# Moving two of eight 4 MB cache copies to the end of the program

**Profiler page.** The page is one execution under the profiler, slowest core; times in us unless marked ns, Lnnn a source line. Parts: engine busy times, 40 slices in busy tenths (PEclk is TensorE's granted clock), DMA queues, the critical chain, the costliest instruction groups (busy, mean ns, idle before and its releaser), DMA issues.

```text
span 1361.9 us, 15599 instructions
## 1 busy us (share of the span) xinstructions
PE 1319.8 (97%) x6603; PEld 673.5 (49%) x6603; DVE 371.6 (27%) x524; ACT 214.3 (16%) x394; POOL 25.3 (2%) x50
## 2 busy tenths in 40 slices
PE   9999999999999999999999999999999999999987
PEld 7787888888853333333333343333333333233336
DVE  3078734211331212222121111212212121221223
ACT  3312145332020110111100011000010000010021
POOL 0000121000000000000000000000000000000000
PEclk9999999999999999999998999999999999999999
DMA  9999999999968999999999999999999999999970
GB/s 389 358 305 382 344 390 380 302 325 390 404 253 352 428 426 428 427 428 430 425 429 429 426 429 427 427 427 428 427 429 429 427 429 429 427 429 428 427 302 33
DMA packets 50040, 531.26 MB, mean 390 GB/s; under 512 B 5373, under 2 KB 5885, under 8 KB 20997
## 3 DMA queue, kind: packets, MB, share of 16 engines
q1 hardware_dynamic: 34500, 470.43, 82.8%
q10 hardware_dynamic: 13841, 54.68, 11.3%
q0 software_dynamic: 1648, 5.39, 1.2%
HBM read 525.10 MB, written 59.00 MB: 429 GB/s over the span
## 4 chain that ended last, share of the span: by engine, by line
PE 73%; DMA 19%; issue 3%; ACT 2%; DVE 1%; POOL 0%; SPq 0%; ACTq 0%; DVEq 0%
PE PS L898 37%; DMA ring<-in_wexp 15%; PE PS L601 12%; PE PS L914 4%; PE PS L953 3%; PE PS L797 3%; DMA Zb<-in_w_ple_gate 2%; PE PS L1086 2%; PE PS L820 2%; PE PS L935 2%; PE PS L905 1%; ACT Zb L1311 1%; DMA ring<-in_kt 1%; PE PS L689 1%; PE PS L618 1%
## 5 line engine op out<-in xcount | busy, mean ns | idle before, releaser
L898 PE MATMUL PS<-ring,Zb 128*64 128x512 f32 x2304 | 513.5, 597 | 11.6 <-DMA ring<-in_wexp 10.4
L898 PEld LDWEIGHTS PS<-ring,Zb 128*64 128x64 f32 x2304 | 160.6, 137 | 324.7 <-issue 296.3
L601 PE MATMUL PS<-HL,ring 128*128 128x264 f32 x1024 | 232.2, 386 | 0.0
L601 PEld LDWEIGHTS PS<-HL,ring 128*128 128x128 f32 x1024 | 193.1, 190 | 32.7 <-issue 0.4
L1678 DVE COPY attT<-PS 64x512 f32<-64x512 f32 x32 | 21.9, 684 | 325.1 <-PE PS L898 325.1
L1319 ACT ACTIVATE Zb<-Zb 128x512 f32<-128x512 f32 x32 | 20.2, 630 | 447.8 <-DVE Zb L1658 447.8
L898 PE MATMUL PS<-Zb 128*64 128x512 f32 x376 | 85.4, 595 | 2.5 <-DMA Zb<-in_wexp 2.5
L898 PE MATMUL PS<-HL,Zb 128*64 128x512 f32 x368 | 83.4, 595 | 2.7 <-DMA HL<-in_wexp 2.5
L1648 DVE TENSOR_TENSOR xc<-xc,PS 128x528 f32<-128x528 f32 x64 | 44.9, 701 | 108.8 <-PE PS L953 106.8
L953 PE MATMUL PS<-Zb,attT 128*128 128x264 f32 x240 | 71.6, 419 | 0.0
L1311 ACT ACTIVATE Zb<-PS 128x512 f32<-128x512 f32 x32 | 19.1, 597 | 326.3 <-PE PS L920 326.3
(11 more groups left out here) (264 smaller groups left out, 890.2 us busy)
## 6 DMA issues: line engine op xcount, KB each, us to landing
ring<-in_wexp SPq DMA_DIRECT2D x144, 2048.0 KB, 25.6
Zb<-in_wexp SPq DMA_DIRECT2D x23, 2048.0 KB, 25.8
HL<-in_wexp SPq DMA_DIRECT2D x23, 2048.0 KB, 27.0
ring<-in_win SPq DMA_DIRECT2D x16, 2048.0 KB, 13.5
out_kvs<-in_cache ACTq DMA_DIRECT2D x8, 4032.0 KB
out_kvs<-in_cache ACTq DMA_DIRECT2D x8, 1984.0 KB
ring<-in_kt SPq DMA_DIRECT2D x2, 2048.0 KB, 16.8
ring<-in_vt SPq DMA_DIRECT2D x2, 2048.0 KB, 14.2
```

What stands on the lines that cost most here:

```text
L601: last = mm(PS[:, z_bank(n), 0:T], w[:, k, t * P:(t + 1) * P], hT[:, k, :], start=(k == 0), stop=(k == KT - 1))
L898: last = mm(PS[CAP * h:CAP * (h + 1), bank, :], src[:, k, f:f + CAP], part(k, h) if alone else w[:, k, h * CH:(h + 1) * CH], start=(not se ...
```

**Old kernel.**

- median of 3 runs: 1362.63 us (1361.59 to 1363.42)
- profiled execution: 1363.77 us, span 1361.9 us
- TensorE busy: 1319.8 us (97%)
- ScalarE busy: 214.3 us (16%)
- moved by DMA: 531.26 MB, mean 390 GB/s
- of it by ScalarE's queue (q10): 54.68 MB
- expert weights, each load: 2048 KB, 25.6 us from issue to landing
- cache copies, third group: 8 of 4032 KB
- last matmul of the gate ends: about 1354 us

**Computes.**

```python
def attend_sample(q, k, v, caches):
    for g, (window, dil) in enumerate(GROUPS):      # windows 128, 512, 1024 rows here
        k_all = jnp.concatenate([cache[:, :, 0], k[:, :, sl]], axis=1)
        v_all = jnp.concatenate([cache[:, :, 1], v[:, :, sl]], axis=1)
        ...
        news.append(jnp.stack([k_all[:, -wb:], v_all[:, -wb:]], axis=2))
...
x = x + merged @ w_out
x = x + moe(rmsnorm(x, g_ffn), ...)                 # 32 experts, top 4, 12 MB of weights each
x = x + sigmoid(rmsnorm(x, g_ple) @ w_ple_gate) * (ple @ w_ple)
```

**Patch.** Two calls of `shift` on ScalarE move to the last stage, behind the root of the last normalisation and a wait for the gate's weights.

```diff
                 if it in (2, 4):
                     both(it // 2 + 5)
-                if it == 6:
-                    shift(act, 2, 6)
             act.wait_ge(S.z_evac, NZ)
             A(Z[:, ZGA:ZGA + KT, :], Z[:, ZGA:ZGA + KT, :], ACT.Sigmoid).then_inc(S.sig_z, 1)
-            shift(act, 2, 7)
             for g in range(NG):
                 shift_rest(act, g)
...
                 root(3, rstd[:, :], PS[:, 4, 0:T], 1.0 / D).then_inc(S.rms_ok, 1)
+                act.wait_ge(S.wpg_in, 32)
+                for b in (6, 7):
+                    shift(act, 2, b)
                 for m in range(KT):
                     act.wait_ge(S.pg_ev, m + 1)
                     A(sgp[:, m, :], sgp[:, m, :], ACT.Sigmoid).then_inc(S.pg_sig, 1)
```

**Predicted.** The prediction took TensorE's freeing of slots to bound the front, and the late copies and last store finishing nearly together to set the end. Its sum was 1362.6 + 0 + 1 = 1363.6 us, range 1361.2 to 1369.5.

**Effect.** Run time stayed within half a per cent, up by 0.34%.

| | before | changed |
|---|---|---|
| median of 7 runs each | 1362.63 us (1361.59 to 1363.42) | 1366.32 us (1365.24 to 1369.34) |
| ratio | | 1.0034, 95% interval 1.0023 to 1.0044 |
| span of the profiled execution | 1361.9 us | 1364.4 us |
| last sum on VectorE ends | 1356.15 us | 1354.55 us |
| from there to the end of the span | 5.75 us | 9.85 us |

What follows compares the result with a forecast made beforehand.

Steps and rivals of the forecast that it cites:

- Taking 8.26 MB out of the attention and dense stages gives nothing: Stretch that loses the two copies, about 315 to 380 us: term 0, at most a few tenths of a microsecond.
- The copies run at 355 GB/s, in 23 us, and with the stores end near 1361 us: Program's end, behind the root at 1333.2 us: copies alone end near 1359.5 us, the three output stores push that to 1361.
- The worst case, 250 GB/s and 1371 us: Program's end: copies alone run at 250 instead of 355 GB/s, take 33 us, kernel ends at about 1371 us.
- Copies and last store finish nearly together, so the end moves by 1 to 2 us: Program's end: copies through at about 1361 us against a span of 1361.9 us before; entered in the sum as 1 us.
- ScalarE's two issues are hidden: ScalarE between root and first sigmoid: the sigmoid's 1.03 us wait hides most of the issue time, about 1 us.
- the branch that it gave 0.34: Whole kernel: the outcome slower, beyond a change within 0.2%, chance 0.34.

**Why the prediction was right, and which term was too small.**

The main cause: the two copies are issued so late that their transfer outlasts the computation. With the stores their data takes 28.3 us, from 1332.7 us to 1361.0 us, in a program whose last sum ends at 1354.6 us; the time from the last sum to the end grew from 5.75 to 9.85 us, by 4.1 us, and the median by 3.7 us, from 1362.63 to 1366.32 us. The last store waits with them: it landed 6.8 us after its issue in place of 2.8, within 0.2 us of the copies. Issued 7 us earlier, ahead of the root, the same two copies cost nothing (1363.62 us beside 1364.07 us of the kernel before in the same set of runs), and its last store landed in 2.5 us. With only one copy late the kernel took 1363.82 us, no more than before. A third late copy made the stretch from the last sum to the end another 12.8 us longer.

Point by point:

- *Taking 8.26 MB out of the attention and dense stages gives nothing.* Held, as far as the noise lets it be seen. With both copies left out altogether the kernel took 1364.88 us beside 1364.07 us (ratio 1.0008, interval 0.9994 to 1.0021). The reason was read rightly from the trace before: the DMA engines were idle at 380 to 388 and 404 to 408 us, with the weights' loads behind waits for slots that TensorE had still to free, and TensorE was busy for all of 315 to 388 us. A stretch at a DMA share of 1.00 that ends in such an idle time, and in which no engine waits for a transfer, is not what limits the program.
- *The copies run at 355 GB/s, in 23 us, and with the stores end near 1361 us.* Nearly, and in part by luck, as two terms missed in opposite directions. The data took longer: 28.3 us, where the forecast had some 24.8 (23.3 for the copies, 1.5 for the stores). The forecast's own rate gives 3.0 us for the stores' 1.08 MB, not 1.5. The rest is a rate a little lower, 342 GB/s between 1333 and 1360 us at a share of 0.99 (the expert weights came at 428 GB/s at a share of 1.01), and an end at which only some engines still had work (share 0.75 from 1359.0 to 1359.5 us, 0.15 from 1360.5 to 1361.0 us). The start came sooner: the data began to move 1.1 us behind the root, not some 3, as the issue began together with the root. From the end of the root to the last data it came to 29.4 us, against 27.8 forecast. The worst case, 250 GB/s and 1371 us, did not come.
- *Copies and last store finish nearly together, so the end moves by 1 to 2 us.* They do finish together (within 0.2 us, near 1361.4 us), but this is the step with the wrong size. The landing time of the copies, 1361, was held against the end of the whole span before, 1361.9. But the last data is not the end. Before, the last store's data was through near 1358.4 us, it landed at 1359.0 us, and the span ended at 1361.9 us, 3.5 us behind the data; with the change the data was through at 1361.0 us and the span ended 3.4 us later. This closing stretch belongs behind the copies as a term of the sum, and the forecast put it at nothing. 1333.2 + 27.8 + 3.5 is 1364.5, 2.6 us above the span before, and with the measured 29.4 it is 4.2 us above; the time from the last sum to the end grew by 4.1 us and the median by 3.7. The forecast had 1.
- *ScalarE's two issues are hidden.* Held: 2.34 us from the root to the first sigmoid, 2.33 before.

So the direction and the mechanism (no gain in front, a tail of copies at the end) were right, and 1366.3 us lies in the stated range, but above the likeliest value of 1363.6 us: the forecast gave 0.6 to a change within 0.2%, and the outcome, 0.34% slower, is the branch that it gave 0.34.

On the shared engines, the Trainium skill, page "DMA: Bandwidth & Descriptors", section "Issuing engines are not separate DMA queues", says that DMAs of all issuing engines run on the same 16 DMA engines and interleave. The trace agrees: with ScalarE's copies in flight, SyncE's stores landed in 8.5 us in place of 2.4. The same page, section "Anatomy of one DMA", puts about 2 us on top of the data of one DMA (measured there on the GpSimd path), most of it until the target memory confirms the last byte. The trace agrees on the size and not on the place. Before the change the last store, 264 KB and alone on the engines, landed 2.8 us after its issue; at the 428 GB/s of the expert weights its data would take 0.6 us (an estimate), so about 2.2 us are on top. But only about 0.5 us lie between its last data and its landing. The 3.0 us from there to the end of the span are not of this DMA; what fills them was not tried.

**What to carry to other kernels.**

Work that nobody waits for is free only until it is the last thing in flight: set its issue, its transfer at its own rate and the closing time behind the last data against the end of the computation. Here 8.26 MB were free when they were issued 31 us before the last sum ended (1324 against 1355.1 us), and cost 4 us at 23 us (1331.2 against 1354.6 us). And before traffic is moved out of a busy stage, look whether the DMA engines go idle right behind it, and whether any engine waits for a transfer within it; if they go idle and none waits, as here, the stage has nothing to gain.

**What the runs showed of the hardware.**

- Copies from device memory to device memory were slower than loads at the same share of the DMA engines: 342 GB/s with a few stores among them (share 0.99), 340 GB/s over 11.5 us of one copy and a store (share 1.00), against 428 GB/s of weight loads (share 1.01). Bytes moved once are counted in both. The copies also move in smaller packets (54.68 MB in 13841 packets on ScalarE's queue, 4 KB each, against 470.43 MB in 34500 on the queue of the loads, 13.6 KB on average), and no run here tells the effect of the packets from that of the copying.
- From the last landing to the end of the span it was 2.7 to 3.0 us in all six kernels, whether a store or a copy landed last.
- A third copy of 4 MB issued right behind two others held ScalarE. Two took 1.38 us to issue, three took 11.08 us (the third alone 9.68), and the ScalarE instructions behind them stood still, as the timeline of the kernel with three late copies has it:

```profile
1332.68 11.08 ACTq L420 DMA_DIRECT2D out_kvs<-in_cache  x3
...
1343.79 1.28 ACT L1373 ACT_TABLE_LOAD   x1 [10.63 <-issue]
```

The first sigmoid came 11.9 us behind the root in place of 2.3 us. It did no harm here: the last sum ended at 1356.08 us, 22.9 us behind the root as before the change. The last sum waits for the last product, and the late sigmoids had caught up with the products by then. What sets the limit on queued work was not tried.
